# Seven fp32 mean products of an encoder layer, each made two fp32r products of a split square

**Trace summary.** The page is one execution under the profiler, slowest core; times in us unless marked ns, Lnnn a source line. Parts: engine busy times, 40 slices in busy tenths (PEclk is TensorE's granted clock), DMA queues, the critical chain, the costliest instruction groups (busy, mean ns, idle before and its releaser), DMA issues.

```text
span 1127.0 us, 16654 instructions
## 1 busy us (share of the span) xinstructions
PE 1117.0 (99%) x6359; PEld 916.7 (81%) x6359; DVE 633.1 (56%) x845; ACT 453.7 (40%) x677; POOL 76.4 (7%) x72
## 2 busy tenths in 40 slices
PE   9999999999999999999999999999999999999997
PEld 7888888888888777887888878888888888888886
DVE  6755554553333587757698867656555555542223
ACT  6422232332222465646847565434232323321223
POOL 0000000000000010000143320020000000000000
PEclk9999999999999999999999999999999999999999
DMA  6332323333322443212221123422244333332321
GB/s 198 125 106 80 112 86 100 98 124 103 103 95 74 163 117 117 95 57 83 74 90 57 58 77 102 159 94 94 80 126 121 100 113 115 115 107 95 102 84 75
DMA packets 51650, 114.78 MB, mean 102 GB/s; under 512 B 21904, under 2 KB 25104, under 8 KB 51344
## 3 DMA queue, kind: packets, MB, share of 16 engines
q1 hardware_dynamic: 32752, 105.16, 28.6%
q10 hardware_dynamic: 18848, 8.92, 2.8%
HBM read 105.41 MB, written 4.19 MB: 97 GB/s over the span
## 4 chain that ended last, share of the span: by engine, by line
PE 93%; DVE 4%; ACT 2%; DMA 1%; issue 1%; ACTq 0%; DVEq 0%
PE ps L1269 26%; PE ps L1271 25%; PE ps L1270 25%; PE ps L1294 4%; PE ps L1296 4%; PE ps L1295 4%; PE ps L1415 1%; PE ps L1542 1%; DVE w_lo L831 1%; PE ps L1398 1%; PE ps L1399 1%; ACT w_hi L441 1%; DMA xT<-xT_dram 0%; PE ps L1535 0%; PE ps L1518 0%
## 5 line engine op out<-in xcount | busy, mean ns | idle before, releaser
L1269 PE MATMUL ps<-h_hi,w_hi 128*128 128x512 f32 x1024 | 405.0, 395 | 0.5 <-DVE w_lo L831 0.5
L1271 PE MATMUL ps<-h_hi,w_lo 128*128 128x512 f32 x1024 | 398.8, 389 | 0.0
L1270 PE MATMUL ps<-h_lo,w_hi 128*128 128x512 f32 x1024 | 398.7, 389 | 0.0
L831 DVE TENSOR_TENSOR w_lo<-raw,w_hi 128x1024 fp32r<-128x1024 f32 (+2 forms) x190 | 233.3, 1230 | 180.1 <-ACT w_hi L441 174.0
L441 ACT ACTIVATE w_hi<-raw 128x1024 fp32r<-128x1024 f32 (+1 forms) x182 | 194.7, 1080 | 181.6 <-PE ps L1271 73.7
L1269 PEld LDWEIGHTS ps<-h_hi,w_hi 128*128 128x128 f32 x1024 | 192.2, 188 | 44.2 <-issue 3.0
L1270 PEld LDWEIGHTS ps<-h_lo,w_hi 128*128 128x128 f32 x1024 | 192.2, 188 | 42.2 <-issue 2.9
L1271 PEld LDWEIGHTS ps<-h_hi,w_lo 128*128 128x128 f32 x1024 | 192.2, 188 | 40.3
L513 ACT ACTIVATE g_hi<-un 128x512 fp32r<-128x512 f32 (+1 forms) x44 | 27.8, 632 | 220.1 <-DVE un L831 220.1
L831 DVE TENSOR_TENSOR un<-ps,rs 128x512 f32<-128x512 f32 x44 | 30.4, 690 | 98.0 <-PE ps L1271 98.0
L1269 PE MATMUL ps<-g_hi,w_hi 128*128 128x512 f32 x176 | 68.5, 389 | 0.0
(11 more groups left out here) (239 smaller groups left out, 1154.9 us busy)
## 6 DMA issues: line engine op xcount, KB each, us to landing
raw<-up_dram SPq DMA_DIRECT2D x86, 512.0 KB, 3.3
raw<-proj_dram SPq DMA_DIRECT2D x26, 512.0 KB, 3.5
raw<-down_dram SPq DMA_DIRECT2D x16, 704.0 KB, 4.0
raw<-down_dram SPq DMA_DIRECT2D x22, 512.0 KB, 3.2
raw<-gates_dram SPq DMA_DIRECT2D x16, 512.0 KB, 3.3
raw<-branch_dram SPq DMA_DIRECT2D x8, 512.0 KB, 3.3
raw<-wout_dram SPq DMA_DIRECT2D x8, 512.0 KB, 3.3
x_spill_dram<-xT ACTq DMA_DIRECT2D x1, 2048.0 KB, 7.0
```

The costliest lines, as they stand in the source:

```text
L831: return V.tensor_tensor(out, a, b, op)
L1269: T.matmul(ps[:, bank, :], w_hi[:, slot, cols], moving_hi(j), start=start and j == 0, stop=False)
L1270: T.matmul(ps[:, bank, :], w_hi[:, slot, cols], moving_lo(j), start=False, stop=False)
L1271: ins = T.matmul(ps[:, bank, :], w_lo[:, slot, cols], moving_hi(j), start=False, stop=stop and j == tiles - 1)
```

**Starting point.**

| quantity | value |
|---|---|
| time, median of three runs | 1128.64 us |
| time of the profiled execution, its span | 1128.96 us, 1127.0 us |
| TensorE busy | 1117.0 us (99%) |
| VectorE busy | 633.1 us (56%) |
| ScalarE busy | 453.7 us (40%) |
| chain that ended last: TensorE, VectorE, ScalarE | 93%, 4%, 2% |
| one fp32 pass of a head mean (L1447), 10 in all | 590 ns |
| one fp32r product of the projection (L1271) | 389 ns |
| square of a key or query tile (L658), ScalarE | 632 ns |
| VectorE pass over 128x512 (L831) | 690 ns |

**Reference program.**

```python
def rmsnorm(x, g):
    y = x32 * lax.rsqrt(jnp.mean(x32 * x32, axis=-1, keepdims=True) + NORM_EPS)
    return (y * g.astype(jnp.float32)).astype(x.dtype)
...
x = x + 0.5 * swiglu(rmsnorm(x, ffn1_norm_g[l]), ffn1_w_gate[l], ffn1_w_up[l], ffn1_w_down[l])
h = rmsnorm(x, mix_norm_g[l])
aq, ak, av, hq, hff, hfb, hi, hg, ga, gb = split_columns(h @ w_in[l])
...
q = apply_rope(rmsnorm(q.reshape(B, S, ATTN_HEADS, HEAD_DIM), q_g), cos, sin)
k = apply_rope(rmsnorm(k.reshape(B, S, ATTN_KV_HEADS, HEAD_DIM), k_g), cos, sin)
```

**Change tried.** The first token mean and the means behind the recurrence stay as they are. For the other seven, ScalarE copies the fp32 square to an fp32r tile, VectorE subtracts that from the square into a second one, and TensorE multiplies both with an fp32r copy of the ones or of the head matrix. All seven share the two new tiles.

```diff
+        head_r = at("head_r", 100, [P, P], F32R)
+        ones_slot = (BASE["proj"] + AHEAD) % W_SLOTS
+        ones_r = w_hi[:, ones_slot, UW + S // 2:DW]
+        sum_hi, sum_lo = at("sum_hi", 96, [P, S], F32R), at("sum_lo", 98, [P, S], F32R)
...
+            def sum_high(m):
+                act.wait_ge(sum_done, 8 * m + 8)
+                A(sum_hi[:], sq_sum[:], ACT.Copy).then_inc(sumhi_done, 1)
...
+                        if first and k == 2 and q == 0:
+                            sum_high(2)
                         split_hi(base + 2 * q + AHEAD, it, UW)
...
                     split_hi(base + n + AHEAD)
+                    if n == 0:
+                        A(ones_r, ones, ACT.Copy).then_inc(ones_ready, 1)
+                        sum_high(1)
...
                     if m:
                         act.wait_ge(qms_done, m)
+                        act.wait_ge(qsqlo_done, m)
+                    if m == 0:
+                        act.wait_ge(mix_loaded, 16)
+                        A(head_r[:], c["head_mean"], ACT.Copy).then_inc(head_ready, 1)
                     A(q_sq[:], qk[:, m, :], ACT.Square).then_inc(qsq_done, 1)
+                    act.wait_ge(qsq_done, m + 1)
+                    A(sum_hi[:], q_sq[:], ACT.Copy).then_inc(qsqhi_done, 1)
...
+            def sum_low(m):
+                dve.wait_ge(sumhi_done, m)
+                tt(sum_lo[:], sq_sum[:], sum_hi[:].bitcast(F32), ALU.subtract).then_inc(sumlo_done, 1)
...
+                        if first and k == 2 and q == 0:
+                            sum_low(2)
                         split_lo(c0 + AHEAD, it, UW)
...
                 if i == 0:
+                    sum_low(1)
                     split_lo(base + 1 + AHEAD)
                     rms_factor(1)
...
                     dve.wait_ge(rope_done, m + 1)
+                if 1 <= i <= 5:
+                    dve.wait_ge(qsqhi_done, i)
+                    tt(sum_lo[:], q_sq[:], sum_hi[:].bitcast(F32), ALU.subtract).then_inc(qsqlo_done, 1)
...
                 if m == 0:
                     pe.wait_ge(small_loaded, 16)
-                T.matmul(ps[:, MEAN_BANK, :], ones, sq_sum[:], start=True, stop=True).then_inc(mean_done, 1)
+                    T.matmul(ps[:, MEAN_BANK, :], ones, sq_sum[:], start=True, stop=True).then_inc(mean_done, 1)
+                    return
+                pe.wait_ge(ones_ready, 1)
+                pe.wait_ge(sumlo_done, m)
+                T.matmul(ps[:, MEAN_BANK, :], ones_r, sum_hi[:], start=True, stop=False)
+                T.matmul(ps[:, MEAN_BANK, :], ones_r, sum_lo[:], start=False, stop=True).then_inc(mean_done, 1)
...
-                    pe.wait_ge(qsq_done, m + 1)
+                    pe.wait_ge(head_ready, 1)
+                    pe.wait_ge(qsqhi_done, m + 1)
+                    pe.wait_ge(qsqlo_done, m + 1)
                     if m:
                         pe.wait_ge(qeps_done, m)
-                    T.matmul(ps[:, 4, :], c["head_mean"], q_sq[:], start=True, stop=True).then_inc(qms_done, 1)
+                    T.matmul(ps[:, 4, :], head_r[:], sum_hi[:], start=True, stop=False)
+                    T.matmul(ps[:, 4, :], head_r[:], sum_lo[:], start=False, stop=True).then_inc(qms_done, 1)
```

More of the change, by code:

```diff
@@ L214, in build @@
         hi_done, lo_done, unit_done = sem("hi_done"), sem("lo_done"), sem("unit_done")
+        ones_ready, sumhi_done, sumlo_done = sem("ones_ready"), sem("sumhi_done"), sem("sumlo_done")
         x_done, sq_done, sum_done = sem("x_done"), sem("sq_done"), sem("sum_done")
@@ L227, in build @@
         qhi_done, qlo_done = sem("qhi_done"), sem("qlo_done")
+        head_ready, qsqhi_done, qsqlo_done = sem("head_ready"), sem("qsqhi_done"), sem("qsqlo_done")
         qn_done, rope_done = sem("qn_done"), sem("rope_done")
```

**Outcome.** New time over old: 1.0046, so close to no change.

The changed kernel takes 1134.29 us in the median of six runs (1132.95 to 1134.87), against 1128.76 us before; the ratio is 1.0046, with a 95% interval of 1.0035 to 1.0056. It is slower by 5.5 us.

A forecast was written before the change was run, and what follows sets the result against it. TensorE bounds the kernel almost everywhere, with VectorE and ScalarE setting a second pace around the head means. 1128.6 + 5.3 (delay of the first scores) - 0.4 (third norm) = 1133.5 us, range 1130.8 to 1135.6.

The forecast's parts named there:

- a mean falls from 0.87 to 0.45 us: At seven split means, two fp32r products replace one fp32 product on TensorE, giving back 2.9 us if nothing waits.
- TensorE would wait 2.7 us at the second token norm: Behind the first projection unit, the subtraction follows a VectorE weight split; TensorE waits 2.7 us and is 2.1 us late.
- the ring of read, square, factor, scale and next read: At the head means, ScalarE's copy lengthens each 7.06 us turn by about 0.7 us; TensorE's turn falls to 5.9 us.
- TensorE to wait for the subtractions and for the mean's bank: At the head means, as their chain comes later, TensorE starts to wait for both; no separate size was given.
- the ring's slip: Between the head means and first scores, longer turns add 3.2 us on top of the 2.1 us late start.
- four or five turns: Number of head-mean turns, each about 0.7 us longer, over which 3.2 us of delay was to build up.
- the delay of the scores: The first scores, which already waited 0.7 us for the queries, were to come about 5.3 us later.
- the third norm gives back 0.4 us: At the third token norm there is time for the split, so 0.4 us returns; nothing later takes up the delay.
- The prediction's price for a change without waits: Split squares ready before TensorE asks in both places, only cheaper products left: 1125.7 us; chance of faster 0.04.

**Why the prediction was nearly right.**

The main cause, stated outright: the split squares are made by ScalarE and VectorE at the two places where these engines, and not TensorE, set the pace. The change costs 5.5 us (1128.76 to 1134.29). With the five head means alone split the kernel lost 3.3 us, with the two token means alone 2.2 us. The head means lose by a ring: VectorE reads one projection unit, its square, a weight split, the factor and the scaling follow on ScalarE and VectorE, and only then is the next unit read. In its profiled execution, 4.0 us longer than that of before, TensorE waits 2.6 us for the split square of the second token norm, 2.9 us for the copy of two head means out of their bank and 2.0 us for the queries of the first scores, where before it waited 0.7 us in all at these places.

- The prediction said that a mean falls from 0.87 to 0.45 us of TensorE's time, 2.9 us for seven. It does: 0.46 us in the trace. By the Trainium skill, "FP8 and Floating Point Precision", section "TensorE Precision Notes", a true fp32 product makes four passes through the array; by the trace, 0.87 us is 3.8 of the 0.227 us steps of an fp32r product, which comes near to four.
- It said that TensorE would wait 2.7 us at the second token norm, because VectorE's subtraction follows a weight split, and be 2.1 us late behind it. The wait was 2.63 us, and the next unit's read was 2.18 us late. With the token means alone split, the kernel took 1130.90 us, and the ring of the head means turned in 7.05 us as before. The sum itself was not late: GpSimd ended it at 370.49 us in the changed kernel, but ScalarE began its copy at 373.90 us, behind a table load of 1.28 us and a weight split of 1.06 us in its list. No run made the split earlier.
- It said that the ring of read, square, factor, scale and next read takes 0.7 us more per turn, from ScalarE's copy. Turns went from 7.05 to 7.72 us. With the head means alone split they were 7.72 us and the kernel took 1132.09 us; with the copies on GpSimd, and VectorE's subtraction kept, they were 7.05 us again. It expected TensorE to wait for the subtractions and for the mean's bank; the trace puts both waits (2.9 us) down to the bank, with the subtraction ending 0.1 us ahead of it.
- It sized the ring's slip at 3.2 us on top of 2.1, by "four or five turns". That term was too large: the slip was 2.5 us, and the scores came 4.39 us later, not 5.3. The ring began 1.93 us late at the read of unit 2; its first turn, which had taken 7.25 us with a wait of the square for the fp32 mean, became 0.47 us longer, and three more turns got 0.65 to 0.68 us each: 1.93 + 0.47 + 2.0 = 4.4 us. So there were four turns, and the copy cost less than 0.7 us in the first.
- It left out TensorE's clock. In some executions the granted clock falls behind such a wait to the lower of its two levels, 1.2 GHz, and products start 0.43 us apart instead of 0.23, which cost about 1.6 us where it was traced. In the traces this followed a wait of 2.64 us in the kernel with GpSimd copies (granted 0.56 from 376.1 to 380.0 us) and one of 1.9 us in the kernel with the head means alone (0.61 from 431.6 to 436.0 us). Two of the changed kernel's six runs, with a mean clock of 0.999, took 1133.0 us; the other four, at 0.997 or 0.998, took 1133.9 to 1134.9, and so set the median. That the clock fell in those four is inferred from their means and from the other kernels; the changed kernel's only trace is of a run in which it stayed up. By the Trainium skill, "TensorE: Matmul & The Clock Gate", section "Part 1: The HAM clock gate (the "warmup" mystery)", 512-column products start 426.7 ns apart at 1.2 GHz; the trace's 0.43 us agrees.
- The two misses are of opposite sign: 0.9 us too much for the delay of the scores (0.7 of it in the ring's slip, 0.2 in its start), and about 1.5 us left out, probably the clock's. 1133.5 us was predicted and 1134.29 measured; that the misses partly cancel is luck.
- It said that the third norm gives back 0.4 us and that nothing else is regained. The trace has 4.44 us of delay at that norm and 4.0 at the end. With the long waits taken out (copies on GpSimd, the second token mean in fp32) the kernel took 1128.32 us, 0.4 us under the 1128.75 of before, a difference within the measurement's interval. From the first head mean to the first scores it was 0.17 us faster, though the five cheaper head products had saved 2.1 us: TensorE spent the rest waiting. The prediction's price for a change without waits, 1125.7 us, counted all seven cheaper products in full; the five at the head means were not on the path that sets when the scores start.

**What to carry to other kernels.**

A TensorE that is 99% busy can still be held, for a few units, by a chain through other engines that comes round once a unit and that the spare PSUM banks just hide. Before work is moved from TensorE to ScalarE or VectorE, the turn of that ring is to be laid beside TensorE's turn (here 7.05 us against 6.34, the 385.83 to 392.17 us from one head mean to the next before the change): 0.4 us saved per head mean bought next to nothing, while the 0.67 us that the copy added to a turn was paid in every turn but the first, which paid 0.47. A copy that must be made belongs on an engine that has idle time in the ring, as GpSimd had here: with the copies there the turn was 7.05 us again. And where the engines that would make a split are busy with other work just when the product is due, one slower product can be better than two steps ahead of two faster ones: beside these GpSimd copies, the second token mean left in fp32 took the kernel from 1131.21 to 1128.32 us.

**What the runs showed of the hardware that was not expected.**

A wait of 1.9 to 2.6 us by TensorE, in the midst of an otherwise full stream, was in some executions followed by the lower clock (granted 0.56 from 376.1 to 380.0 us in the kernel with GpSimd copies), and in others not, as in the profile of the change, where the clock stayed at 1.00 behind 2.63 us. What decides between the two was not found. The kernel with GpSimd copies and an fp32 second token mean, which has no such long wait, ranged over 0.85 us in ten runs (1127.97 to 1128.82), the three with such waits over 2.5 us each in ten runs (head means alone, token means alone, all split with GpSimd copies): a wider spread went with it.

GpSimd's copy of a 128x512 tile to fp32r took 0.61 to 0.62 us where VectorE waited for it, and 0.94 us where VectorE was at work on the rotation beside it. VectorE's addition in that rotation took 0.98 us beside such a copy, and 0.69 us in the kernel before, where GpSimd makes no such copy.
